# Norm weights of a hybrid mixer and FFN step, taken as columns instead of broadcast rows

### What does this kernel compute?

```python
def rmsnorm(x, g):
    y = x * lax.rsqrt(jnp.mean(x * x, axis=-1, keepdims=True) + EPS)
    return y * g

def layer(x, ...):
    hm = rmsnorm(x, p['g_pre_mix'])
    mix, st = token_mixers(hm, ...)          # ends in concat([out_a, out_b]) @ w_out
    x = x + rmsnorm(mix, p['g_post_mix'])
    hf = rmsnorm(x, p['g_pre_ffn'])
    ff = (jax.nn.silu(hf @ p['w_gate']) * (hf @ p['w_up'])) @ p['w_down']
    return x + rmsnorm(ff, p['g_post_ffn']), st
```

### Which lines change?

The three broadcast loads are gone. All four norm weights are loaded as 16 rows of 128 each at the start and turned by one transpose into 64 columns. The column of `g_pre_ffn` becomes the scale of the `hi` and `lo` split of `w_gate` and `w_up`. The FFN input is no longer multiplied row-wise; 1/rms goes into an 80 x 80 diagonal, and a product with it both scales and turns the residual. `g_post_mix` and `g_post_ffn` are spread over rows by 16 transposes each of a column read with stride zero, and copied out of PSUM by ScalarE.

```diff
@@ sync
-            for n in range(15, U_FFN + 12):
-                load(n)
-            sp.wait_ge(mix_normed, 4)
-            sp.dma_start(g_post[:], a["g_post_ffn"].broadcast_to((TO, D))).then_inc(g_last_loaded, 16)
-            for n in range(U_FFN + 12, N_UNITS):
+            for n in range(15, N_UNITS):
                 load(n)
@@ tensor
-            pe.wait_ge(g_loaded, 16)
-            pe.transpose(psum[:, 7, 0:KT], g_rows[:], ident[0:KT, 0:KT]).then_inc(rows_turned, 1)
+            pe.wait_ge(g_loaded, 64)
+            pe.transpose(psum[:, 7, 0:4 * KT], g_rows[:], ident[0:4 * KT, 0:4 * KT]).then_inc(rows_turned, 1)
...
+            def turn_g(first):
+                for k in range(KT):
+                    m = pe.transpose(psum[0:TO, 4 + k // 4, P * (k % 4):P * (k % 4 + 1)],
+                                     g_col[:, first + k:first + k + 1].to_broadcast([P, TO]), ident[:])
+                    if k % 4 == 3:
+                        m.then_inc(g_turned, 1)
             for i, c in enumerate(OUT_ORDER):
+                if i == 3:
+                    pe.wait_ge(fin_ev, 1)
+                    pe.wait_ge(n_ready, 2)
+                    turn_g(KT)
...
-            pe.wait_ge(fin_ev, 1)
-            pe.wait_ge(n_ready, 2)
+            pe.wait_ge(g_kept, 4)
             for b in range(2 * H):
...
+            pe.wait_ge(diag_ready, TT + 1)
             for k in range(KT):
-                if k % 4 == 0:
-                    pe.wait_ge(hid_normed, k // 4 + 1)
-                m = pe.transpose(psum[:, k // 4, TO * (k % 4):TO * (k % 4 + 1)],
-                                 mix[:, P * k:P * (k + 1)], ident[0:TO, 0:TO])
+                m = pe.matmul(psum[:, k // 4, TO * (k % 4):TO * (k % 4 + 1)], xres[:, P * k:P * (k + 1)], hid_diag[:],
+                              start=True, stop=True)
...
             pe.wait_ge(h_lo_ready, HGROUPS)
+            turn_g(3 * KT)
             for n in range(FFN_LAST, N_UNITS):
@@ scalar
                 for half in halves(n):
-                    act.activation(hi_of(n)[:, half], raw_of(n)[:, half], ACT.Copy).then_inc(hi_ready, 1)
+                    if n >= U_FFN and FFN_UNITS[n - U_FFN][0] != "down":
+                        k = 2 * KT + FFN_UNITS[n - U_FFN][2]
+                        act.activation(hi_of(n)[:, half], raw_of(n)[:, half], ACT.Copy,
+                                       scale=g_col[:, k:k + 1]).then_inc(hi_ready, 1)
+                    else:
+                        act.activation(hi_of(n)[:, half], raw_of(n)[:, half], ACT.Copy).then_inc(hi_ready, 1)
...
-            act.dma_start(g_rows[:], a["g_pre_mix"].rearrange("o (k p) -> (o k) p", p=P)).then_inc(g_loaded, 16)
+            for i, name in enumerate(("g_pre_mix", "g_post_mix", "g_pre_ffn", "g_post_ffn")):
+                act.dma_start(g_rows[KT * i:KT * (i + 1), :], a[name].rearrange("o (k p) -> (o k) p", p=P)
+                              ).then_inc(g_loaded, 16)
...
+                if n >= U_OUT + 14:
+                    for q in range(2 * (n - U_OUT - 14), 2 * (n - U_OUT - 13)):
+                        act.wait_ge(g_turned, q + 1)
+                        act.activation(g_post[:, 512 * q:512 * (q + 1)], psum[0:TO, 4 + q, :], ACT.Copy
+                                       ).then_inc(g_kept, 1)
                 hi(n + 2)
...
+                if n in (FFN_LAST, FFN_LAST + 1):
+                    for q in range(2 * (n - FFN_LAST), 2 * (n - FFN_LAST) + 2):
+                        act.wait_ge(g_turned, 4 + q + 1)
+                        act.activation(mix[:, 512 * q:512 * (q + 1)], psum[0:TO, 4 + q, :], ACT.Copy)
@@ vector, lo(n)
+                    if n >= U_FFN and FFN_UNITS[n - U_FFN][0] != "down":
+                        k = 2 * KT + FFN_UNITS[n - U_FFN][2]
+                        dve.scalar_tensor_tensor(out=lo_of(n)[:, half], in0=raw_of(n)[:, half], scalar=g_col[:, k:k + 1],
+                                                 in1=hi_of(n)[:, half].bitcast(F32), op0=ALU.mult, op1=ALU.subtract
+                                                 ).then_inc(lo_ready, 1)
+                        continue
                     dve.tensor_tensor(lo_of(n)[:, half], raw_of(n)[:, half], hi_of(n)[:, half].bitcast(F32),
                                       ALU.subtract).then_inc(lo_ready, 1)
@@ vector, FFN input
-            dve.wait_ge(xr_ready, 4)
-            for cols in chunks:
-                dve.scalar_tensor_tensor(out=mix[:, cols], in0=xres[:, cols], scalar=stat[0:TO, 3, 6:7],
-                                         in1=g_ffn[:, cols], op0=ALU.mult, op1=ALU.mult).then_inc(hid_normed, 1)
+            dve.tensor_scalar(hid_diag[:], ident[0:TO, 0:TO], stat[0:TO, 3, 6:7], None, ALU.mult).then_inc(diag_ready, 1)
@@ vector, last norm
-                                         in1=g_post[:, cols], op0=ALU.mult, op1=ALU.mult).then_inc(ff_normed, 1)
+                                         in1=mix[:, cols], op0=ALU.mult, op1=ALU.mult).then_inc(ff_normed, 1)
@@ gpsimd
             pool.dma_start(xres[:], x_rows[T0:T, :]).then_inc(late_loaded, 16)
-            for tile, name in ((g_post, "g_post_mix"), (g_ffn, "g_pre_ffn")):
-                pool.dma_start(tile[:], a[name].broadcast_to((TO, D))).then_inc(late_loaded, 16)
```

More of the change, by code:

```diff
@@ L219, in build @@
     conv_tail = const("conv_tail", [P, 8, 2 * HIST])
-    n0 = const("n0", [P, H])
-    exp_neg_m = const("exp_neg_m", [P, H])
+    n0_exp = const("n0_exp", [P, 2 * H])
+    n0, exp_neg_m = n0_exp[:, 0:H], n0_exp[:, H:2 * H]
     stat = const("stat", [P, 4, 8])
     head = const("head", [P, 4, H])
-    bgate = const("bgate", [36, 1])
-    m0s = const("m0s", [H, 1])
-    decay = const("decay", [P, H])
+    singles = const("singles", [P, 8])
+    decay, ones, m0s, bgate = singles[:, 0:H], singles[:, 4:5], singles[0:H, 5:6], singles[0:36, 6:7]
     sel = const("sel", [H, H, P])
+    u_own_at = place[0]
     u_own = const("u_own", [P, 8, TO])
@@ L237, in build @@
     lam32 = const("lam32", [P, 2, 2, PAIRS])
-    ones = const("ones", [P, 1])
     r_bt = const("r_bt", [P, PT, H])
-    g_col = const("g_col", [P, KT])
-    hid_sq = const("hid_sq", [TO, 4])
+    g_col = const("g_col", [P, 4 * KT])
     raw1 = [at(f"raw1_{s}", [P, UNIT], RING + 8 * KB * s) for s in range(RAW1)]
@@ L285, in build @@
     junk = [at(f"junk{s}", [P, D], RING + 8 * KB * (RAW1 + s)) for s in range(2)]
-    g_rows = at("g_rows", [KT, P], M + 90.5 * KB)
+    g_rows = at("g_rows", [4 * KT, P], M + 90.5 * KB)
     dis = at("dis", [PAIRS, 16, P], M + 56 * KB)
@@ L360, in build @@
     xres = at("xres", [TO, D], M)
-    after_va = M + 53 * KB + -(-TT * H * VA1 * 4 // 32) * 32
-    g_post = at("g_post", [TO, D], after_va)
-    g_ffn = at("g_ffn", [TO, D], after_va + 8 * KB)
+    g_post = at("g_post", [TO, D], X2)
     sq_row = at("sq_row", [TO, D], X2)
+    sq_mix = at("sq_mix", [TO, 512], u_own_at)
+    hid_diag = at("hid_diag", [TO, TO], M + 8 * KB)
+    hid_sq = at("hid_sq", [TO, 4], M + 8.5 * KB)
     mix = at("mix", [TO, D], X2 + 24 * KB)
@@ L446, in build @@
         gate_ready, ob_ready, ob_hi, ob_lo = sem("gate_ready"), sem("ob_ready"), sem("ob_hi"), sem("ob_lo")
-        late_loaded, g_last_loaded = sem("late_loaded"), sem("g_last_loaded")
+        late_loaded, g_turned = sem("late_loaded"), sem("g_turned")
         norm_mean, norm_root = sem("norm_mean"), sem("norm_root")
         mix_sums, mix_normed, xr_ready = sem("mix_sums"), sem("mix_normed"), sem("xr_ready")
-        hid_sums, hid_normed = sem("hid_sums"), sem("hid_normed")
+        hid_sums, g_kept = sem("hid_sums"), sem("g_kept")
         ht_turned, ht_hi_ready, ht_lo_ready = sem("ht_turned"), sem("ht_hi_ready"), sem("ht_lo_ready")
@@ L1305, in _ @@
             act.wait_ge(rows_turned, 1)
-            act.activation(g_col[:], psum[:, 7, 0:KT], ACT.Copy).then_inc(chan_ready, 1)
+            act.activation(g_col[:], psum[:, 7, 0:4 * KT], ACT.Copy).then_inc(chan_ready, 1)
             for stage, t, *part in ACT_PIPE:
@@ L1640, in _ @@
                     act.wait_ge(unit_done, n)
-                    if n == U_OUT + 8:
-                        act.wait_ge(n_ready, 2)
-                    act.activation(sq_row[:, 512 * c:512 * (c + 1)], psum[0:TO, c, :], ACT.Square,
+                    if n > U_OUT + 4:
+                        act.wait_ge(mix_sums, (n - U_OUT) // 4 - 1)
+                    act.activation(sq_mix[:], psum[0:TO, c, :], ACT.Square,
                                    accum_out=stat[0:TO, 3, c:c + 1]).then_inc(mix_sums, 1)
@@ L1648, in _ @@
                         act.activation(stat[0:TO, 0, 4:5], ones[0:TO, :], ACT.Sqrt)
+                if n >= U_OUT + 14:
[3 more added lines that the diff above has]
+                                       ).then_inc(g_kept, 1)
                 hi(n + 2)
             act.wait_ge(unit_done, U_FFN)
-            act.activation(sq_row[:, 512 * OUT_ORDER[3]:512 * (OUT_ORDER[3] + 1)], psum[0:TO, OUT_ORDER[3], :],
```

(8 more changed lines are left out.)

### Where does the old version spend its time?

How to read it: one execution, slowest core, us unless ns; L and a number is a source line. 1 busy time by engine, 2 the same in 40 slices (tenths; PEclk the granted TensorE clock), 3 DMA queues, 4 the chain that set the end, 5 groups by cost and what they waited for, 6 DMA issues and landing times.

```text
span 921.3 us, 12411 instructions; the slowest of 8 cores (910.8 to 921.3 us)
## 1 busy us (share of the span) xinstructions
PE 865.7 (94%) x4958; PEld 618.1 (67%) x4958; DVE 596.2 (65%) x707; ACT 519.4 (56%) x708; POOL 248.7 (27%) x341
## 2 busy tenths in 40 slices
PE   5899999999999989998899899999899999899995
PEld 5799989877777767675557566666565655555553
DVE  3643322533256494734987888897778778778776
ACT  4542413543363343456867578776766666766664
POOL 0003912593289799990010000000000000000001
PEclk9799989999999999997999899999999999999998
DMA  8752322233332365859799999999999999999993
GB/s 239 130 102 48 70 48 53 85 92 93 93 92 69 93 134 120 161 160 319 233 268 341 331 328 343 339 346 329 340 335 344 339 329 344 332 336 341 339 346 110
DMA packets 62908, 204.86 MB, mean 222 GB/s; under 512 B 17149, under 2 KB 19409, under 8 KB 48690
## 3 DMA queue, kind: packets, MB, share of 16 engines
q1 hardware_dynamic: 59878, 199.86, 70.4%
q0 software_dynamic: 800, 3.09, 1.3%
q10 hardware_dynamic: 2172, 1.12, 0.4%
HBM read 202.21 MB, written 1.83 MB: 221 GB/s over the span
## 4 chain that ended last, share of the span: by engine, by line
PE 33%; DMA 13%; DVE 5%; issue 2%; ACT 2%; POOL 0%; POOLq 0%; DVEq 0%; ACTq 0%
PE psum L1242 24%; DMA raw<-in_w_down 9%; PE psum L711 4%; DMA raw<-in_w_gate 3%; DVE lo L1735 3%; ACT hi L1299 1%; PE psum L1255 1%; PE psum L1187 1%; PE psum L1095 1%; DVE sg L2140 0%; PE psum L1170 0%; DVE oa L2047 0%; POOL xres L2358 0%; PE psum L1058 0%; DVE c0n L2095 0%
## 5 line engine op out<-in xcount | busy, mean ns | idle before, releaser
L1735 DVE TENSOR_TENSOR lo<-raw,hi 128x1024 fp32r<-128x1024 f32 x320 | 358.9, 1167 | 81.0 <-ACT hi L1299 80.1
L1299 ACT ACTIVATE hi<-raw 128x1024 fp32r<-128x1024 f32 x320 | 306.9, 1009 | 128.1 <-PE psum L1242 75.5
L1722 DVE SCALAR_TENSOR_TENSOR lo<-raw,g_col,hi 128x512 fp32r<-128x512 f32 (+1 forms) x96 | 108.4, 1170 | 119.1 <-ACT hi L1283 66.2
L1242 PE MATMUL psum<-hi,ht_hi 128*80 128x512 f32 x352 | 140.8, 400 | 10.7 <-ACT sg L1680 5.5
L1242 PE MATMUL psum<-lo,ht_hi 128*80 128x512 f32 x352 | 139.3, 396 | 0.0
L1242 PE MATMUL psum<-hi,ht_lo 128*80 128x512 f32 x352 | 139.1, 395 | 0.0
L739 PE MATMUL psum<-hi,xt_hi 128*128 128x512 f32 x320 | 133.7, 418 | 5.7 <-DVE lo L1722 5.7
L739 PE MATMUL psum<-lo,xt_hi 128*128 128x512 f32 x320 | 129.1, 403 | 0.0
L739 PE MATMUL psum<-hi,xt_lo 128*128 128x512 f32 x320 | 128.9, 403 | 0.0
L2358 POOL TENSOR_TENSOR xres<-xres,mix 80x512 f32<-80x512 f32 x3 | 4.2, 1404 | 397.8 <-DVE mix L2169 397.8
L739 PEld LDWEIGHTS psum<-hi,xt_hi 128*128 128x128 f32 x320 | 76.1, 238 | 18.8 <-issue 5.1
(11 more groups left out here) (416 smaller groups left out, 1150.7 us busy)
## 6 DMA issues: line engine op xcount, KB each, us to landing
raw<-in_w_down SPq DMA_DIRECT2D x44, 1024.0 KB, 32.5
raw<-in_w_in SPq DMA_DIRECT2D x64, 512.0 KB, 5.1
raw<-in_w_gate SPq DMA_DIRECT2D x32, 1024.0 KB, 26.6
raw<-in_w_up SPq DMA_DIRECT2D x32, 1024.0 KB, 28.1
raw<-in_w_out SPq DMA_DIRECT2D x16, 1024.0 KB, 18.6
raw<-in_w_gate SPq DMA_DIRECT2D x16, 768.0 KB, 28.2
raw<-in_w_up SPq DMA_DIRECT2D x16, 768.0 KB, 25.2
xrow<-in_x_rows SPq DMA_DIRECT2D x4, 1024.0 KB, 12.1
```

The costliest lines, as they stand in the source:

```text
L1242: m = pe.matmul(psum[0:TO, bank + c, :], rows[rp], w[wp][:, 512 * c:512 * (c + 1)], start=(k == 0 and wp == 0 and rp == 0 and (stage != "d ...
L1299: act.activation(hi_of(n)[:, half], raw_of(n)[:, half], ACT.Copy).then_inc(hi_ready, 1)
L1722: m = dve.scalar_tensor_tensor(out=lo_of(n)[:, cols], in0=raw_of(n)[:, cols], scalar=g_col[:, k:k + 1], in1=hi_of(n)[:, cols].bitcast(F32) ...
L1735: dve.tensor_tensor(lo_of(n)[:, half], raw_of(n)[:, half], hi_of(n)[:, half].bitcast(F32), ALU.subtract).then_inc(lo_ready, 1)
```

### What were the times without the change?

| | before |
|---|---|
| median of 3 runs | 920.77 us (919.89 to 921.44) |
| profiled execution: its own time | 923.1 us |
| profiled execution: span of the slowest core | 921.3 us (all cores 910.8 to 921.3) |
| PE / DVE / ACT busy share of the span | 94% / 65% / 56% |
| HBM read | 202.21 MB |
| chain of waits, largest shares | PE 33%, DMA 13% |

### Did it help?

The edit hardly moved the run time (-0.18%).

| | before | after |
|---|---|---|
| median on the chips of the first comparison | 921.13 us | 918.41 us |
| ratio to before | | 0.9982 (95% interval 0.9974 to 0.9991) |
| the same pair on another chip | 926.36 us | 924.93 us, ratio 0.998 (0.997 to 0.9989) |
| profiled execution: own time, span | 923.1 us, 921.3 us | 917.61 us, 915.8 us |
| HBM read | 202.21 MB | 200.27 MB |

The change makes the kernel 0.2% faster: 1.7 us by the first ratio (0.8 to 2.4 by its interval) and 1.8 us by the second; 4.2 us were forecast. The two medians of the first row lie 2.7 us apart; the text goes by the ratios.

A forecast was written before the change was run, and what follows sets the result against it. Weight transfers were taken to bound the kernel from about 480 us on. Removing the loads (-5.8 us) and adding the second set of transposes (+1.6 us) gave -4.2 us, so 916.5 us, between 911.5 and 920.

The forecast's parts named there:

- The bytes set the time: From about 480 us on, weight transfers hold the kernel; about 18 us of arithmetic and stores follow the last.
- 5.8 us for all three: Gain from removing the three 0.655 MB broadcast loads, 1.9 us each at 340 GB/s.
- It adds 16 small transposes of TensorE twice: Added TensorE work: one set ahead of the FFN, one before the last four units, about 1.8 us per set.
- Delay is hidden: First set of transposes, ahead of the FFN: transfers go on there, so its about 1.8 us do not count.
- The second set of transposes: Before the last four units, weights almost all there: counted in full less some slack, +1.6 us.
- The scaled splits: In the FFN: ScalarE's half 1.15 us, 2.3 us per unit against over 3 us for its 1 MB; hidden, VectorE's too.
- The feared case: Gate and up units: VectorE's fused subtraction makes engines set the pace, 925 us with both transpose sets; slower had chance 0.11.

### Why the gain was under half of the forecast

**Main cause.** The transfers set the end, and taking the three broadcast loads of 640 KB out of the unchanged kernel gains 8.6 us by itself (ratio 0.9907). The change gives about half of that back in its first 11 us: the norm weights now come as four loads of 8 KB at the start, the first transpose waits for all four instead of one, the last lands at 10.8 us where the one had landed at 5.3 us, and the whole kernel runs 4 us late. With only that wait put back the changed kernel went from 0.998 to 0.9932 of the time before, 4.4 us; with only the four loads and that wait added, the unchanged kernel became 3.5 us slower (1.0038). The measured gain is 1.7 to 1.8 us.

Point by point:

- "The bytes set the time": right. The kernel without the loads, and otherwise as before, is faster, and a product that held the FFN up by 3.4 us could be taken away without moving the end, because the FFN grew by 2.7 us. But the margin is thin: after the change TensorE was busy for 50.0 of 50 us in the middle of the FFN on one chip, at a DMA share of 0.99.
- "5.8 us for all three": too small. The term measured 8.6 us (6.9 to 10.2) on the slowest core, 7.2 us in the mean of the eight. While two of the loads were under way, between 460 and 480 us, the queues moved only 285 GB/s in the mean, against 323 GB/s without them; but most of this was made up by 520 us (341 against 327 GB/s), and what is left is by estimate 0.6 us. Another 1.2 us is that the slowest core lies closer to the others without the loads. Why it does, and what the rest is, stays open; with the interval there may be no rest.
- "It adds 16 small transposes of TensorE twice": the failed step. This was meant as the whole list of additions, and the wait at the start stood at nothing, though the diff raises it from 16 to 64, from one load to four. The runs showed 4.4 us for it in the changed kernel and 3.5 us in the unchanged one, as much as the whole forecast gain. The product with the diagonal, 7.11 us ahead of the FFN, was not priced either, but no cost of it shows at the end. Three loads of 8 KB look free by their bytes. But each is issued about 0.45 us after the one before, at the same time as 4 MB of rows that SyncE issues, and they land at 4.7, 7.2, 7.8 and 8.5 us from their issue. The Trainium skill, page "DMA: Bandwidth & Descriptors", section "Issuing engines are not separate DMA queues", says that loads started by ScalarE, SyncE or GpSimd all run on the same 16 DMA engines and interleave. By that rule a small load of ScalarE shares the engines with SyncE's large ones, and the trace fits: the same 8 KB take 4.7 us as the first and 8.5 us as the fourth. No run took SyncE's loads away, so how much of the 8.5 us is theirs and how much that of the three small loads ahead is not shown.
- "Delay is hidden" ahead of the FFN, said of the first set of transposes: no run took that set out alone. For the product with the diagonal it is right: it costs 3.4 us there and nothing that shows at the end. It does not hold for a delay at the very start. A late FFN leaves the queue with the work it has already been given; a late `w_in` shifts every transfer behind it too, since a load waits until the unit that had its buffer is done: the changed kernel had moved 1.0 MB less by 440 us than with its start put back, and 1.2 MB less by 880 us.
- The second set of transposes, ahead of the last four units and counted as 1.6 us: nothing. Without it the stage from the FFN's first to its last product took 383.5 to 384.4 us, against 382.8 to 383.9 us with it.
- The scaled splits: ScalarE's half was forecast at 1.15 us and had a mean of 1.07 us, VectorE's fused half 1.19 us against 1.17 us for the plain subtraction. The feared case, VectorE setting the pace, did not come.

The account then reads, in us: loads -8.6, start +4.4 (measured in the changed kernel), together -4.2, and measured -1.8. That the first two make just the forecast 4.2 is chance: against the forecast, the start is 4.4 worse, the loads are 2.8 better and the second set of transposes 1.6 better. The remaining 2.4 us lie between the unchanged kernel without loads (0.9907, interval up to 0.9925) and the changed one with its start put back (0.9932, from 0.9918), run on different chips. The intervals overlap, and no run separated the first set of transposes or the scaled splits, so this part stays open.

### What carries over to other kernels?

Price a new wait at the start of a kernel by when the last of its loads lands in the profile, not by its bytes: in this kernel every later stage and every transfer moved with it, while a delay of 3.4 us later on vanished in a full transfer queue. When the transfers set the end, count the megabytes moved by a later point in both kernels before saying what a load costs: the low GB/s of one stretch can be made up in the next, and the DMA share shows neither. And put a wait only on what its consumer uses; the other three columns were first needed about 480 us later.

### What did the runs show of the hardware?

- A float32 product and a float32 transpose of the same size are not the same work. For 16 blocks of 80x128, each against an 80x80 matrix, the trace records 32 instructions for the product with the diagonal, 7.11 us, and 16 for the transposes of the kernel with rows put back, 2.40 us. That is 0.22 us against 0.15 us each, both at the lower of TensorE's two clocks (1.2 GHz instead of 2.4, granted clock 0.50), so the clock is not what sets them apart. The transposes, and the stretch they lie in:

```profile
515.05 2.40 PE L1208 MATMUL psum<-ident,mix 80*128 80x80 f32 x16 [2.41 <-DVE mix L2154]
```

```profile
515.00:517.00 2.00, 1.95 (x15) 1.96 (x16) 2.00 (x7) 0.93 (x3) 0.00 (x0) 0.50 0.99 291
```

- Ahead of the product with the diagonal TensorE had idled from 513.1 to 515.3 us. Stretches of the kernel after, in the columns of the earlier trace rows:

```profile
508.00:512.00 4.00, 4.00 (x37) 3.88 (x36) 2.67 (x5) 3.32 (x10) 0.00 (x0) 1.00 1.01 334
...
514.00:516.00 2.00, 0.71 (x3) 0.71 (x4) 1.66 (x10) 0.20 (x1) 0.00 (x0) 0.50 1.04 352
...
524.00:526.00 2.00, 2.00 (x6) 1.16 (x5) 2.00 (x3) 0.95 (x1) 0.00 (x0) 0.50 0.98 403
526.00:528.00 2.00, 2.00 (x7) 1.21 (x6) 2.00 (x2) 0.38 (x1) 0.00 (x0) 0.66 0.09 37
528.00:530.00 2.00, 2.00 (x10) 1.30 (x9) 1.38 (x2) 1.82 (x2) 0.00 (x0) 1.00 0.28 66
```

  The clock stays at 0.50 through the product and the FFN's first products, and just behind them the DMA share falls to 0.09: SyncE waited there for 13.4 us for a unit of the FFN to free its buffer, and the queue ran empty for about 3 us. Such a gap shows wherever the product is kept: between 520 and 540 us the DMA share was 0.83 to 0.88 in the mean of eight cores, and 0.99 with rows. Even this did not show at the end when the product was taken out.
- The Trainium skill, page "TensorE: Matmul & The Clock Gate", section "What's actually happening", says that the clock follows how busy the engine has been recently. The trace agrees: the granted clock was 1.00 in the busy stretch and 0.50 behind the idle one.
- The same kernel took 921 us on one chip, 924 us on another and 926 us on a third. The pace of transfers and engines lies so close in the FFN that on the third chip TensorE waited in it again after the change, for 2.8 to 4.9 us between 700 and 800 us.
